# Two overflow weight buffers and three fixed ones in the expert stage of a decoder layer

## The diff under test

The overflow units get two weight buffers, and `load_over` goes two overflow units ahead; the fixed experts get three buffers, and `load_expert` goes three ahead. The total of five buffers stays.

```diff
-    w_ld = [nc.alloc_semaphore("w_ld%d" % i) for i in range(4)]
+    w_ld = [nc.alloc_semaphore("w_ld%d" % i) for i in range(3)]
...
-    wb += [ar.take("wb%d" % i, [128, 6144], BF16)[:] for i in range(2, 4)]
-    wo = ar.take("wo", [128, 6144], BF16)[:]
+    wb.append(ar.take("wb2", [128, 6144], BF16)[:])
+    wo = [ar.take("wo%d" % i, [128, 6144], BF16)[:] for i in range(2)]
...
     def load_expert(e):
-        pool.dma_start(out=wb[e % 4], in_=wall_d[e * 128:(e + 1) * 128, :]).then_inc(w_ld[e % 4], 16)
+        pool.dma_start(out=wb[e % 3], in_=wall_d[e * 128:(e + 1) * 128, :]).then_inc(w_ld[e % 3], 16)
...
-        pool.memset(wo, 0.0).then_inc(g_one, 1)
-        for e in range(4):
+        for i in range(2):
+            pool.memset(wo[i], 0.0).then_inc(g_one, 1)
+        for e in range(3):
             load_expert(e)
...
         def load_over(k):
-            pool.indirect_dma_start(out=wo, out_offset=None, in_=wall_d,
+            pool.indirect_dma_start(out=wo[k % 2], out_offset=None, in_=wall_d,
                                     in_offset=bass.IndirectOffsetOnAxis(widx[:, k:k + 1], 0),
-                                    bounds_check=lim_w, oob_is_err=False).then_inc(h_wo, 16)
+                                    bounds_check=lim_w, oob_is_err=False).then_inc(h_wo[k % 2], 16)
...
         load_over(0)
         gather(2)
+        load_over(1)
         for u in range(len(UNITS)):
             if u + 3 < len(UNITS):
                 gather(u + 3)
             if u >= 1:
                 kind, k = UNITS[u - 1]
-                if kind == 0 and k + 4 < 32:
+                if kind == 0 and k + 3 < 32:
                     pool.wait_ge(h_dn, 2 * B_OF[u])
-                    load_expert(k + 4)
-                if kind == 1 and k + 1 < 32:
+                    load_expert(k + 3)
+                if kind == 1 and k + 2 < 32:
                     pool.wait_ge(h_dn, 2 * B_OF[u])
-                    load_over(k + 1)
+                    load_over(k + 2)
                 scatter(u - 1)
...
             if kind == 0:
-                pe.wait_ge(w_ld[k % 4], 16 * (k // 4 + 1))
+                pe.wait_ge(w_ld[k % 3], 16 * (k // 3 + 1))
             else:
-                pe.wait_ge(h_wo, 16 * (k + 1))
+                pe.wait_ge(h_wo[k % 2], 16 * (k // 2 + 1))
...
-            w = wb[k % 4] if kind == 0 else wo
+            w = wb[k % 3] if kind == 0 else wo[k % 2]
```

More of the change, by code:

```diff
@@ L1673, in build_nc @@
     h_xo_g = [sem("h_xo_g%d" % i) for i in range(2)]
-    h_wo = sem("h_wo")
+    h_wo = [sem("h_wo%d" % i) for i in range(2)]
     h_t, h_xt, h_gg, h_uu, h_sg, h_hT, h_dn, h_ys = (sem("h_t"), sem("h_xt"), sem("h_gg"), sem("h_uu"), sem("h_sg"),
```

## The program it belongs to

```python
def hier_moe(x, w_rg, b_rg, w_re, b_re, w_ug, w_u, w_d):
    ...
    top_val, top_idx = lax.top_k(e_logits, EXPERT_TOPK)
    top_w = jax.nn.softmax(top_val, axis=-1) * g_prob
    ...
    for gi in range(N_GROUPS):
        hdn = jax.nn.silu(jnp.einsum('nd,edf->nef', x, w_ug[gi])) * jnp.einsum('nd,edf->nef', x, w_u[gi])
        hdn = hdn * comb[:, gi, :, None].astype(hdn.dtype)
        y = y + jnp.einsum('nef,efd->nd', hdn, w_d[gi]).astype(jnp.float32)
    return y.astype(x.dtype)
```

## Baseline

| | us |
| --- | --- |
| median of 3 runs | 3088.01 |
| lowest, highest | 3071.39, 3162.75 |
| the profiled execution, its slowest core's span | 3112.45, 3111.4 |
| span of the eight cores | 3002.1 to 3111.4 |
| TensorE matmul busy | 1536.8 (49%) |
| VectorE, ScalarE, GpSimd busy | 975.4, 741.3, 514.1 |
| overflow weights' load on the chain that ended last | 7% of the span |
| TensorE idle ahead of gate and up (line 1860), put down to the load of `wo` | 285.3 |

### Profiler output for the unedited kernel

The page is one execution under the profiler, slowest core; times in us unless marked ns, Lnnn a source line. Parts: engine busy times, 40 slices in busy tenths (PEclk is TensorE's granted clock), DMA queues, the critical chain, the costliest instruction groups (busy, mean ns, idle before and its releaser), DMA issues. The chain is left out here.

```text
span 3111.4 us, 36978 instructions; the slowest of 8 cores (3002.1 to 3111.4 us)
## 1 busy us (share of the span) xinstructions
PE 1536.8 (49%) x11188; PEld 908.3 (29%) x11188; DVE 975.4 (31%) x2282; ACT 741.3 (24%) x1469; POOL 514.1 (17%) x549
## 2 busy tenths in 40 slices
PE   4946555557444411211129956665434445545550
PEld 2512222343222211111114423223223334334330
DVE  2423344332555400000003423443363222222228
ACT  3545455403233200000002201222241111111113
POOL 0000000000000054454520001000003333333330
PEclk9966566557555555555559988675556777777775
DMA  8530000042000098787761045103412555555439
GB/s 176 160 43 1 1 1 1 27 100 28 1 1 1 10 140 133 125 140 130 129 109 34 1 142 94 29 1 100 120 58 47 127 119 117 117 124 108 102 80 328
DMA packets 138715, 256.96 MB, mean 83 GB/s; under 512 B 35310, under 2 KB 68718, under 8 KB 131360
## 3 DMA queue, kind: packets, MB, share of 16 engines
q0 software_dynamic: 83776, 164.27, 29.5%
q1 hardware_dynamic: 54752, 90.33, 9.4%
HBM read 459.02 MB, written 69.74 MB: 170 GB/s over the span
## 5 line engine op out<-in xcount | busy, mean ns | idle before, releaser
L1036 POOL DMA_INDIRECT kv<-cache_kv,idx x256 | 240.3, 939 | 653.5 <-SPq L123 391.5
L1860 PE MATMUL ps<-xgTo,wo 128*128 128x128 bf16 x1024 | 109.9, 303 | 285.3 <-DMA wo<-w_experts,widx 285.3
L1048 PE MATMUL ps<-qT,kv 128*128 128x8 bf16 x1024 | 58.1, 168 | 274.1 <-DMA kv<-cache_kv,idx 215.4
L1860 PEld LDWEIGHTS ps<-xgTo,wo 128*128 128x128 bf16 x1024 | 102.9, 142 | 288.6 <-issue 288.5
L2147 DVE TENSOR_TENSOR hT<-ps,sgl 128x384 bf16<-128x384 f32 x64 | 31.4, 491 | 484.5 <-PE ps L1860 358.4
L491 PE MATMUL ps<-xnT,whg 128*128 128x512 bf16 (+1 forms) x480 | 120.3, 425 | 73.8 <-ACT h_qs L588 45.4
L1118 DVE TENSOR_TENSOR RA<-RA,E 128x32 bf16<-128x32 bf16 x16 | 3.1, 192 | 472.1 <-ACT RA L1112 472.1
L871 PE MATMUL ps<-RA,pT 128*128 128x129 bf16 x576 | 86.7, 306 | 111.4 <-DVE pT L978 75.7
L2138 DVE COPY yst<-ps 128x512 f32<-128x512 f32 (+1 forms) x192 | 125.8, 684 | 25.7 <-PE ps L1876 17.0
L1048 PEld LDWEIGHTS ps<-qT,kv 128*128 128x128 bf16 x1024 | 44.9, 105 | 286.7 <-issue 286.4
L1111 ACT ACTIVATE raw<-ps 128x512 bf16<-128x512 f32 x16 | 9.6, 597 | 493.7 <-remote 473.8
(11 more groups left out here) (340 smaller groups left out, 3401.2 us busy)
## 6 DMA issues: line engine op xcount, KB each, us to landing
RA<-w_experts POOLq DMA_DIRECT2D x16, 1536.0 KB
wb<-w_experts POOLq DMA_DIRECT2D x16, 1536.0 KB
xt<-xall SPq DMA_DIRECT2D x17, 512.0 KB
xres<-xall SPq DMA_DIRECT2D x4, 2048.0 KB
mst<-cache_mem_k SPq DMA_DIRECT2D x32, 256.0 KB, 2.9
mst<-cache_mem_v SPq DMA_DIRECT2D x32, 256.0 KB
ya<-y_scr SPq DMA_DIRECT2D x8, 1024.0 KB, 10.8
yb<-y_scr SPq DMA_DIRECT2D x8, 1024.0 KB, 13.9
```

What stands on the lines that cost most here:

```text
L1036: pool.indirect_dma_start(out=kv[:, n % KVR, :], out_offset=None, in_=ckv_d, in_offset=bass.IndirectOffsetOnAxis(idx[:, n:n + 1], 0)).then ...
L1048: i_ = pe.matmul(SC[i % 2][:, cc:cc + TS], lhsT=kv[:, n % KVR, h * 128:(h + 1) * 128], rhs=qT[:, h, 2048 + i * TS:2048 + (i + 1) * TS], st ...
L1860: i_ = pe.matmul(PS[2 + 2 * (u % 2) + m][:, c * n:(c + 1) * n], lhsT=w[:, o:o + 128], rhs=xT_[:, kk, 0:n], start=(kk == 0), stop=(kk == 7))
```

## Measured

Run time went down by 3.9%.

| | before | after |
| --- | --- | --- |
| median, us | 3098.85 (4 runs) | 2975.09 (4 runs) |
| lowest, highest | 3071.39, 3162.75 | 2963.39, 3009.09 |
| ratio, 95% interval | 1 | 0.9612 [0.953, 0.9693] |
| one pair of units, median of 8 cores | 20.40 | 16.46 |

The pair is worked out from the trace of each core: the start of the last gate and up matmul that reads the overflow weights less that of the first, by 31 (on core 3 after: (2911.3 - 2403.1) / 31 = 16.39). The pairs account for nearly the whole gain: 31 x (20.40 - 16.46) is 122 us, and the medians differ by 124.

A forecast was written before the change was run, and what follows sets the result against it. With the overflow wait gone, the scatter queued behind load_expert was to bound each pair at 15.2 us, above the DMA floor of 12.4; 5.3 us x 31 pairs, 163 us, takes 3088 to 2925 us, range 2875 to 2990.

The forecast's parts named there:

- The wait for the overflow weights goes: Expert stage, TensorE: the wait for overflow weights, 282.1 us in 30 waits, 9.5 us a pair, disappears with the earlier load.
- Three buffers for the fixed experts are enough: Expert stage: fixed experts' loads, issued three ahead, still have over two pairs for a transfer of 9 us.
- the second memset costs nothing: The new memset lies far ahead of the expert stage and adds no time.
- A floor of 12.4 us a pair from the DMA engines: Expert stage: DMA engines are busy about 12.4 us of each pair and idle for 8, a lower limit on the pair.
- Not all 9.5 us come back: Expert stage: a pair's first eviction needs the previous pair's scatter, queued behind load_expert, so only 5.3 us a pair is saved.
- The size of that loop: Eviction, load_expert's 1.57 MB, scatter about 2 us later: 15 us, taken as 15.2 with some contention among cores.
- the forecast of 163 us saved: Whole expert stage: 5.3 us saved in each of 31 pairs, taking 3088 to 2925 us.
- The way to the other side: Eight cores' denser loads stretch from 9 to 14 us, loop over 20 us, time about 3090 us; within 2% had 0.06.

## Review

### Why the prediction was right in its cause and a little high in its gain

The main cause: before, TensorE waited about 9.5 us in each of the 32 pairs of units (a fixed expert and an overflow block) for a load of overflow weights that moved nothing but was issued 4.7 us behind a fixed expert's load of 1.57 MB on the same queue. Issued a pair earlier into a second buffer, it is never waited for, and the pair falls from 20.40 to 16.46 us. Times 31 pairs that is 122 us, nearly all of the 124 us between the medians, 3098.85 and 2975.09 (ratio 0.9612 [0.953, 0.9693]). The kernel before with its overflow loads simply left out, and nothing else of the change, has a pair of 16.08 us. The kernel before with only the three fixed buffers stays at a ratio of 0.998 [0.9921, 1.0039].

- The wait for the overflow weights goes: right. It was 282.1 us in 30 waits on the slowest core, and there is none after on any core.
- Three buffers for the fixed experts are enough, and the second memset costs nothing: right for the buffers, by the same ratio of 0.998 and because TensorE never waits for them in the changed kernel. The memset lies about 450 us ahead of the stage; the gain is explained without it, and it wasn't tried by itself.
- A floor of 12.4 us a pair from the DMA engines: that figure is the length of the active slices, with the pauses in them counted as busy. By the share of 0.55 the engines are busy 11.3 us of a pair of 20.48. It changed nothing, as another limit stands above both.
- Not all 9.5 us come back, because the three output buffers `yst` hold one pair's blocks, and the scatter that frees one stands behind the fixed expert's load: right. VectorE's evictions, the copies into these buffers, wait 102.6 us in 23 waits for a scatter in the changed kernel. With the scatters issued ahead of the load the pair is 14.08 us, with a fourth output buffer 14.34, against 16.46. The same turn of order made in the kernel before gives 0.9945 [0.9861, 1.0029]: there the limit was still hidden under the other wait. The Trainium skill, "DMA: Bandwidth & Descriptors", section "Two DMAs through the same engine are not ordered", has it that the descriptors of one queue on one DMA engine start in order but are pipelined. By that a scatter that stands behind 1.57 MB starts late. The trace agrees as far as its slices show: 1.58 MB pass in 9.0 us before the eviction that waits for the scatter can go.
- The size of that loop (from an eviction through the issue of the load, its transfer and the scatter behind it to the next pair's eviction) is the step that was off: I took 15 us, and 15.2 a pair, and it measured 16.46, or 16.98 in the pair of core 3 that starts at 2555.64 us. Of the terms of the 15 us, two were too small and one a little too large in that pair.
  - From the end of the load's bytes to the eviction I took 2 us, and it is 3.6. The scatter moves up to 0.52 MB (128 rows of 4 KB), which at the rates of the slices takes about 2.7 us (an estimate), and some 0.9 us are left for its landing, for which I had allowed nothing.
  - From the eviction to the issue of the load I took 2.57 us from the trace before, and it is 3.27. The down matmuls between them take 1.88 us in place of 1.19, as TensorE is at full clock there before and not after.
  - From the issue of the load to the end of its bytes I took 10.4 us, and it is 10.1; the transfer itself took the 9 us that I took for it. With half of it left out, four cores had a pair of 12.1 to 12.4 us, so it does sit in the loop at nearly its full length.
- So the forecast of 163 us saved (31 x 5.3) became 122 (31 x 3.94). The time, 2975 us against 2925 forecast, is inside the forecast's range of 2875 to 2990.
- The way to the other side, eight cores that stretch each other's loads from 9 to 14 us, did not come: the load took 9.0 us in the pair of core 3, and all eight cores have a pair of 16.35 to 16.67.

### What to carry to other kernels

A load that is nearly always empty is not cheap if it stands in a queue behind a full one: look at where in the queue a wait's transfer stands, not at its bytes. When a wait is taken out, look for the next loop that is nearly as long before pricing the gain: here, output buffers that are freed by a small store issued behind a large load. Within one queue, issue what frees a buffer that is needed soon ahead of what is needed three experts later; here that order alone, an edit that takes no memory, took another 2.4 us off a pair of 16.5.

### What the runs showed of the hardware that was not expected

The low clock moved with the idle time. The windows of the kernel before, core 1 (the stretch; busy time and instructions of PE, PEld, DVE, ACT and POOL; then the granted clock, the DMA share, GB/s):

```profile
2610.00:2615.00 5.00, 4.14 (x36) 3.69 (x36) 0.44 (x2) 0.38 (x1) 0.00 (x0) 0.58 0.03 11
2615.00:2618.00 3.00, 2.42 (x22) 1.34 (x21) 2.55 (x4) 0.28 (x1) 0.44 (x1) 1.00 0.00 0
```

with two of its matmul groups there (start, duration)

```profile
2615.82 1.19 PE L1876 MATMUL ps<-wb,hT 128*64 128x512 bf16 x4 [0.58 <-DVE yst L2138]
...
2617.40 2.80 PE L1860 MATMUL ps<-xgTf,RA 128*128 128x192 bf16 x32
```

and the windows of the kernel after, core 3:

```profile
2548.00:2551.00 3.00, 3.00 (x44) 2.29 (x44) 1.80 (x4) 1.79 (x3) 1.08 (x2) 1.00 1.07 197
2556.00:2559.00 3.00, 2.52 (x11) 1.20 (x12) 2.15 (x4) 0.00 (x0) 0.09 (x1) 0.50 0.07 16
2559.00:2564.00 5.00, 5.00 (x39) 4.52 (x37) 0.15 (x1) 1.51 (x2) 3.49 (x4) 0.65 0.85 150
```

Before, TensorE stood still ahead of the overflow block, which then ran mostly at 1.2 GHz (granted 0.58; 32 matmuls in 3.52 us), and the down matmuls between two evictions ran at 2.4 GHz (1.00). After, it stands still 5.4 us within the down matmuls: the overflow block is at full clock (1.96 us), while the down matmuls behind the stop (granted 0.50, 1.88 us for what took 1.19 before) and most of the fixed expert's block (granted 0.65, 4.46 us for what took 2.80 before) are slow. The pair gains nothing from the clock: between 2420 and 2900 us TensorE's matmuls are busy 246.0 us of 480 before and 314.1 after, which is 10.5 us a pair on core 1 before (its pair is 20.52) and 10.7 on core 3 after. And 0.7 us of the low clock's price now lie inside the loop that sets the pair's length. The Trainium skill, "TensorE: Matmul & The Clock Gate", section "Wait — 56ns, not 53.3ns?", gives 106.7 ns a matmul of 128 columns at the low clock and 55.6 at the full one; the trace agrees roughly, with 3.52 / 32 = 110 ns and 1.96 / 32 = 61 ns; each holds the last matmul's whole run, and without it (0.22 us at full clock) the second is (1.96 - 0.22) / 31 = 56 ns.

The two dies parted once the scatter no longer bound all cores: 13.6 us a pair on one and 14.5 to 15.4 on the other with the scatters first, the other way round with half loads (12.1 to 12.4 and 13.7 to 14.4). With the scatters first the slower cores are those on which VectorE starts the overflow unit's product late, 3.4 us behind its last visible input on core 3 and 0.5 on core 4. The cause is open.
